# Loading the constant table earlier, and summing the squares of keys and queries one step earlier

**Trace summary.** One profiled execution on the slowest core, in us unless ns is written; L12 is line 12 of the kernel. 1 busy time (PEld: TensorE's weight loads), 2 busy tenths in 40 slices (PEclk: granted clock), 3 DMA queues, 4 the chain that ended last, 5 costly groups with the idle time before them and its releaser, 6 DMA issues.

```text
span 1716.4 us, 21728 instructions
## 1 busy us (share of the span) xinstructions
PE 1568.0 (91%) x8944; PEld 1232.6 (72%) x8944; DVE 979.8 (57%) x1482; ACT 602.5 (35%) x944; POOL 205.0 (12%) x205
## 2 busy tenths in 40 slices
PE   7997779898779998999989998989989999989998
PEld 1646356546459996786459997789977865479986
DVE  0376776767247776355427777677774453354444
ACT  2335121142134442253224443344433541144442
POOL 0021142000001110033001110001100241001100
PEclk9998979996799999999999999999999999989999
DMA  9444324166247877332337787668874323355551
GB/s 344 145 128 142 98 74 148 62 220 216 78 150 254 285 269 279 104 132 74 123 98 245 258 310 272 240 197 270 284 297 168 109 88 99 109 161 184 185 172 49
DMA packets 192106, 305.44 MB, mean 178 GB/s; under 512 B 6140, under 2 KB 116488, under 8 KB 191880
## 3 DMA queue, kind: packets, MB, share of 16 engines
q1 hardware_dynamic: 189088, 299.45, 51.5%
q10 hardware_dynamic: 2919, 4.61, 0.7%
HBM read 302.99 MB, written 1.05 MB: 177 GB/s over the span
## 4 chain that ended last, share of the span: by engine, by line
PE 76%; DVE 11%; ACT 7%; issue 2%; DMA 2%; POOL 1%; ACTq 0%; DVEq 0%; POOLq 0%
PE ps L373 75%; DVE accs L514 2%; PE ps L376 1%; DVE wlo L1948 1%; ACT whi L1906 1%; DMA ring<-in_ffn_w_down_dram 1%; DMA ring<-in_w_mod_dram 1%; DVE arena L1205 1%; DVE arena L1202 1%; DVE H L1729 1%; ACT arena L1440 0%; DVE H L1795 0%; POOL misc L1776 0%; DVE misc L1507 0%; ACT hhi L1911 0%
## 5 line engine op out<-in xcount | busy, mean ns | idle before, releaser
L1948 DVE TENSOR_TENSOR wlo<-ring,whi 128x1024 fp32r<-128x1024 f32 x264 | 322.6, 1225 | 235.4 <-ACT whi L1906 230.4
L373 PE MATMUL ps<-hhi,whi 128*128 128x256 f32 x1408 | 405.4, 288 | 21.2 <-DVE hlo L1954 16.0
L373 PE MATMUL ps<-hlo,whi 128*128 128x256 f32 x1408 | 401.8, 285 | 0.0
L373 PE MATMUL ps<-hhi,wlo 128*128 128x256 f32 x1408 | 401.6, 285 | 0.0
L1906 ACT ACTIVATE whi<-ring 128x1024 fp32r<-128x1024 f32 x264 | 275.2, 1055 | 310.0 <-PE ps L373 280.2
L373 PEld LDWEIGHTS ps<-hhi,whi 128*128 128x128 f32 x1408 | 273.9, 195 | 23.1 <-DVE hlo L1954 21.9
L373 PEld LDWEIGHTS ps<-hlo,whi 128*128 128x128 f32 x1408 | 274.0, 195 | 1.2 <-issue 1.2
L373 PEld LDWEIGHTS ps<-hhi,wlo 128*128 128x128 f32 x1408 | 273.7, 194 | 0.0
L373 PE MATMUL ps<-ring,H 128*128 128x512 f32 (+1 forms) x608 | 262.9, 583 | 11.0 <-ACT arena L2083 5.6
L373 PEld LDWEIGHTS ps<-ring,H 128*128 128x128 f32 x608 | 113.1, 193 | 129.4 <-issue 114.1
L514 DVE SCALAR_TENSOR_TENSOR accs<-ring,misc,accs 128x512 f32<-128x512 f32 x266 | 201.3, 757 | 3.0
(11 more groups left out here) (288 smaller groups left out, 1398.9 us busy)
## 6 DMA issues: line engine op xcount, KB each, us to landing
ring<-in_w_mod_dram SPq DMA_DIRECT2D x84, 1024.0 KB, 7.3
ring<-in_w_in_dram SPq DMA_DIRECT2D x48, 1024.0 KB, 5.0
ring<-in_ffn_w_gate_dram SPq DMA_DIRECT2D x44, 1024.0 KB, 6.8
ring<-in_ffn_w_up_dram SPq DMA_DIRECT2D x44, 1024.0 KB, 5.4
ring<-in_ffn_w_down_dram SPq DMA_DIRECT2D x44, 1024.0 KB, 6.6
ring<-in_w_out_dram SPq DMA_DIRECT2D x12, 1024.0 KB, 4.9
gates<-in_b_mod_dram SPq DMA_DIRECT2D x7, 512.0 KB, 6.6
ring<-in_w_proj_a_dram SPq DMA_DIRECT2D x2, 1024.0 KB, 5.9
```

Source lines behind the costliest of these rows:

```text
L373: return self.e.matmul(o, lhsT, rhs, start=start, stop=stop)
L1948: v.done(v.e.tensor_tensor(lo, M.slot(key)[:, r0:r0 + rn, :], plain(hi), ALU.subtract), ("split", l, sub, n), *([M.freed(key)] if ends els ...
```

**Starting point.**

- time, median of three (lowest to highest): 1721.8 us (1718.4 to 1724.36)
- the profiled execution's own time, and its span: 1718.4 us, 1716.4 us
- TensorE matmul busy: 1568.0 us, 91% of the span
- VectorE, ScalarE, GpSimd busy: 979.8, 602.5, 205.0 us
- chain that ended last: TensorE 76%, VectorE 11%, ScalarE 7%, DMA 2%
- mean rate of all transfers: 178 GB/s

**Reference program.**

```python
h = _rmsnorm(x, norm_w) * (1.0 + scale[:, None]) + shift[:, None]
hc = _rmsnorm(ctx, norm_w) * (1.0 + scale_c) + shift_c      # 256 tokens each, 1024 wide
...
qkv = jax.nn.silu(_short_conv(qkv_raw, conv_w))             # 5 taps
q, k, v = jnp.split(qkv, [GDN_HEADS * GDN_DK, 2 * GDN_HEADS * GDN_DK], axis=-1)
q = _l2norm(q.reshape(b, l, GDN_HEADS, GDN_DK)) * (GDN_DK ** -0.5)
k = _l2norm(k.reshape(b, l, GDN_HEADS, GDN_DK))

def _l2norm(x):
    return x * lax.rsqrt(jnp.sum(x * x, axis=-1, keepdims=True) + EPS)
```

**Patch.** The constant table is loaded behind the small rows, no longer after a late `w_mod` slot has landed; VectorE and GpSimd wait for it at an earlier place of their programs. The four sums of squares of k are called one step earlier on TensorE, and so are three of the four of q; `act_rms` and `v_normed` of k move one step earlier too.

```diff
-def act_loads(a, name, sem):
+def act_setup(a):
     M = a.M
-    for dst, src in M.loads[name]:
-        a.e.dma_start(dst, src).then_inc(sem, 16)
-    M.steps.note(("in", name), sem, 16 * len(M.loads[name]))
-def act_setup(a):
-    M = a.M
-    act_loads(a, "cvec", M.s_cvec)
-    act_loads(a, "x", M.s_x)
-    a.wait_ge(("cvec turned",))
-    a.done(a.e.activation(M.sc, M.ps(("cvec turned",))[:, 0:24], ACT.Silu), ("sc",), ("free", ("cvec turned",)))
-    a.wait_ge(("rows clear",))
-    act_loads(a, "rows", M.s_rows)
-    act_loads(a, "bc", M.s_bc)
+    for name, sem in (("cvec", M.s_cvec), ("x", M.s_x), ("rows", M.s_rows), ("tab", M.s_tab), ("bc", M.s_bc)):
+        if name == "rows":
+            a.wait_ge(("rows clear",))
+        for dst, src in M.loads[name]:
+            a.e.dma_start(dst, src).then_inc(sem, 16)
+        M.steps.note(("in", name), sem, 16 * len(M.loads[name]))
+        if name == "x":
+            a.wait_ge(("cvec turned",))
+            a.done(a.e.activation(M.sc, M.ps(("cvec turned",))[:, 0:24], ACT.Silu), ("sc",), ("free", ("cvec turned",)))
...
-    a.wait_ge(("first", 3, 0))
-    act_loads(a, "tab", M.s_tab)
# pe_state
-        if 2 <= i <= 5:
-            pe_squares(pe, "k", i - 2)
-        if i >= 10:
-            pe_squares(pe, "q", i - 10)
+        if 1 <= i <= 4:
+            pe_squares(pe, "k", i - 1)
+        if i >= 9:
+            pe_squares(pe, "q", i - 9)
...
-    for j in (2, 3):
-        pe_squares(pe, "q", j)
+    pe_squares(pe, "q", 3)
# act_state
-        if i == 6:
+        if i == 5:
             act_rms(a, "k", M.RSK)
# v_state
-    v.wait_ge(("gb", 3), ("in", "bc"))
+    v.wait_ge(("gb", 3), ("in", "bc"), ("in", "tab"))
...
-        if i == 7:
+        if i == 6:
             v_normed(v, "k", M.KT, M.RSK, 1.0)
# pool_state
     M = g.M
+    g.wait_ge(("in", "tab"))
# pool_masks
-    g.wait_ge(("gg",), ("in", "tab"))
+    g.wait_ge(("gg",))
# v_triangles
-    v.wait_ge(("nbeta",), ("in", "tab"))
+    v.wait_ge(("nbeta",))
```

**Forecast.** TensorE was taken to set the pace, fed first by transfers, then by its own products. Terms: 4 (table) + 10.7 (k sums) + 5.5 (q sums) - 2.5 (earlier keys) = 17.7 us, giving 1739 us, range 1730 to 1746 us.

**Outcome.** The edit cost 1.4% of the run time.

The changed kernel takes 1746.48 us (median of four runs, 1743.59 to 1747.12) where the kernel before took 1723.08 us beside it. The ratio is 1.0136, with a 95% interval of 1.0110 to 1.0162: slower by 19 to 28 us. The profiled execution took 1745.78 us, its span is 1743.7 us.

A forecast was written before the change was run, and what follows sets the result against it.

The forecast's parts named there:

- Where TensorE stands: Second stage: sums of k called earlier hold up the next head's products, 3.8 us once and 2.3 us three times, 10.7 us.
- What is taken back: Second stage, turned keys: normalising keys a step earlier takes back most of a 3.5 us wait, counted as -2.5 us.
- The table: First 40 us: 1.9 MB moved into the `w_mod` stream take about 4.8 us, partly hidden by rate dips; +4 us.
- the prices of the sums: Second stage: TensorE's waits for squares when sums come one step earlier, 10.7 us for k and 5.5 us for q.
- For the keys: Second stage, sums of k: 10.7 us of waits, with 2.5 us returned by normalising the keys a step earlier.
- For the queries: Second stage, three q sums: waits of 1.5 us for each of two and 2.5 for the third; 5.5 us.
- Later stages passed the delay on: After the second stage: later stages, bound by TensorE and chained behind, pass on the 17.7 us almost whole.

**Why the direction was right and the size too small.**

The main cause of the slowdown is the place of the sums of squares in TensorE's program. With the seven sums put back, and all the rest of the change kept, the kernel took 1725.3 us (1.0021 times the kernel before, interval 1.0007 to 1.0036) in place of 1746.5 us (1.0136). With seven of the eight sums called one step earlier, TensorE waits 19.9 us for GpSimd's squares in the second stage, where it waited 2.7 us for them before.

**Where TensorE stands: right.** The prediction said that a sum called one step earlier stands in front of the next head's products until GpSimd has squared the head: 3.8 us once and 2.3 us three times for k. The trace after shows 3.75, 2.32, 2.32 and 2.32 us, each ended by GpSimd. The squares start from a SiLU that ScalarE issues behind the copy of the next head, so they can't be ready when that head's products end. Where the sums stood before, the squares had ended 3.0 us earlier for the first head and 5.3 us for the others, and the sums did not wait. The Trainium skill says of TensorE, in "PSUM — Partial Sum Buffer", section "Engine vs sequencer instructions", that products start and complete in program order; the trace agrees, as head 2, which the kernel before started without any wait, now started at 92.95 us behind the sum that waited until 91.41 us.

**What is taken back: right in the stage.** The prediction counted 2.5 us won by turning the keys earlier. After the change, head 6 started 20.2 us later than before and head 9 only 17.6 us later, so 2.6 us came back. With the roots and the multiplication alone moved, the wait at the turned keys fell from 3.5 to 1.0 us, but the time (0.9994, interval 0.9980 to 1.0007) does not show it.

**The table: right mechanism, somewhat small.** The prediction gave 4 us to 1.9 MB taking transfer time from `w_mod`: 4.8 us at the full rate, less what dips in the rate hide. In the trace after, TensorE's last `w_mod` products start 5.2 us later; with the table alone early they start 4.6 us later and the time rises by 6.4 us (1.0037, interval 1.0022 to 1.0052, or 3.8 to 9.0 us). That the dips hide part of it is not borne out: the delay is the whole 4.8 us or so, and the dips are still there, only some 6 us later. The Trainium skill says in "DMA: Bandwidth & Descriptors", section "Issuing engines are not separate DMA queues", that transfers started by ScalarE and by SyncE run on the same 16 engines and interleave; the trace agrees, as the table on ScalarE's queue delayed `w_mod` on SyncE's. The early waits for the table cost nothing: with only the load put back, TensorE's second stage began at 50.75 us, before the change at 50.49 us.

**The step that failed: the prices of the sums, those of the keys above all.** The prediction added up the lengths of the waits and put what follows a wait at nothing. For the keys it had 8.2 us (10.7 of waits less 2.5). With the keys alone early, head 9 started 10.8 us later and the time rose by 11 us (1.0067, interval 1.0044 to 1.0091, or 7.6 to 15.7 us, which alone would not rule out 8.2); after the whole change head 9 was 10.9 us later, counted from the start of the stage (17.64 less 6.76). The waits and what is taken back were as forecast, so 2.7 us were missing from the term. Of these, 1.7 us are the clock: with the keys alone early TensorE stood 3.75 us, and in the 9.6 us behind that its granted clock was 0.82 on average, a mix of its levels of 1.2 and 2.4 GHz, so that head 2 took 8.7 us in place of 7.0. The Trainium skill's "TensorE: Matmul & The Clock Gate", section "Part 1: The HAM clock gate (the "warmup" mystery)", names these two levels and says that the gate follows how busy the array has been. In that run 1.7 us were lost behind the longest of the four waits and none behind the second. The length of a wait does not settle it alone: with only the load put back, the last wait of 2.3 us was followed by the same 0.82, and head 5 took 8.7 us. The remaining 1 us is spread over the four sums and was not traced further.

For the queries it had 5.5 us. With them alone early, TensorE waits 9.2 us where it waited 3.7 (1.1 for VectorE, 2.7 for GpSimd), which is 5.5 us more, but the agreement is partly luck. The first two waits were sized well (1.47 us each for 1.5). The third was 3.1 us for 2.5. The last sum waits 3.1 us, where 2.7 was to stay, since its SiLU is queued on ScalarE behind exponentials that need the decay products, and these now come behind the third sum. Against that, the 1.1 us wait for VectorE, which the prediction did not count, is gone. The time rose by 8 to 10 us (1730.02 us against 1721.65; 1.0057, interval 1.0037 to 1.0077), and the turned values started 8.4 us later: the decay products behind the third wait ran at a granted clock of 0.66, before the change at 1.00, which cost some 1.5 us, and 0.8 us was there before the first moved sum. In the trace of the whole change the same stretch, from head 9 to the turned values, grew by only 4.4 us (22.1 less 17.6), with head 9 at 3.7 us in place of 5.2. So the term of the queries was short in one trace and not in the other.

**The sum.** 17.7 us was forecast and 23.4 us measured; 1746.5 us lies just above the range of 1730 to 1746. In the pair of profiles the 22.1 us at the end of the second stage are 5.2 for the transfers (4 forecast), 1.6 for a lower clock between the stages (the last section; not forecast), 10.9 for the keys (8.2) and 4.4 for the queries (5.5). By the times of the parts measured alone they are 6.4, 11 and 8 to 10 us, which add to somewhat more than the whole, within intervals of 3 to 4 us either way; so the share of the queries stays open between 4 and 10 us. Later stages passed the delay on, as forecast: 24.2 us at the start of the next layer, and 27.3 us at the end, where the profiled execution of the kernel before was the shortest of its four.

**What to carry to other kernels.**

On an engine that runs in program order, moving a consumer one step earlier pays only if its producer is ready by then: compare the producer's end with the end of the step it is moved behind, across all engines of the chain. Here the squares ended 2.3 to 3.8 us after that point. Add to such a wait what the clock may lose behind it (1.7 us here, behind some of the waits), and look for the engines that feed the next producer, since a wait delays them as well. A load that moves ahead of transfers which TensorE waits for costs about its bytes at the full rate, though it is issued from another queue: here 1.9 MB delayed the products by 4.6 to 5.2 us. At its old place the rate was as high, 364 to 451 GB/s from 33 to 48 us, but TensorE waited for no transfer there.

**What was not expected of the hardware.**

The granted clock differs between executions in a stretch where nothing had changed. Between the first and the second stage TensorE runs 32 products of 2 columns and then 32 transposes, without a gap in its records. Tables of stretches (start and end, length; busy time of PE, PEld, DVE, ACT, POOL; granted clock; DMA share; GB/s), first the kernel before:

```profile
40.10:43.80 3.70, 3.70 (x34) 3.69 (x33) 0.68 (x1) 0.00 (x0) 0.00 (x0) 1.00 1.01 350
43.80:49.10 5.30, 5.30 (x33) 5.10 (x32) 3.25 (x10) 3.37 (x7) 0.00 (x0) 0.68 1.06 380
```

The same for the kernel after:

```profile
45.30:50.30 5.00, 5.00 (x33) 5.00 (x32) 0.68 (x1) 0.00 (x0) 0.00 (x0) 0.71 1.04 371
50.30:55.80 5.50, 5.50 (x33) 5.37 (x32) 3.27 (x10) 3.41 (x7) 0.00 (x0) 0.64 0.26 86
```

The same for the kernel with the table alone early:

```profile
44.80:48.40 3.60, 3.60 (x34) 3.58 (x33) 0.68 (x1) 0.00 (x0) 0.00 (x0) 1.00 1.04 382
48.40:52.10 3.70, 3.70 (x33) 3.47 (x32) 2.82 (x10) 2.95 (x7) 0.00 (x0) 1.00 0.80 266
```

These 64 instructions take 9.0, 10.5 and 7.3 us, and the clock falls while TensorE's records show it busy throughout. With the roots of k alone moved, a change far behind this stretch, it was 0.72 and then 0.64. So 1.6 us of the 6.8 us by which the second stage starts later in the profile after are this lower clock, which also comes with nothing changed ahead of it. Why it falls in one execution and not in another stays open, and so does whether the early table makes it more frequent: the stretch took over 10 us in two of the three traces with the table early, and in one of the five with it late.
